# Weight units queued in the order in which their buffer slots come free, in a decoder layer on 8 cores

### What is the reference?

```python
q, k, v, u = split(rms_norm(x) @ w_in)
att = diff_attention(q, k, v)                       # 4 heads, ALiBi
y = gelu(s5_scan(u))                                # complex diagonal scan over time
y = rms_norm(y * sigmoid(y @ w_glu))
x = x + rms_norm(concat([att, y]) @ w_out)
mk, mv = rms_norm(mem) @ w_mk, rms_norm(mem) @ w_mv # 256 memory tokens
x = x + rms_norm(mem_attend(rms_norm(x) @ w_mq, mk, mv) @ w_mo)
x = x + rms_norm((silu(h @ w_gate) * (h @ w_up)) @ w_down)
```

### Which lines change?

Only the order in which the queue issues loads is changed, between the last load of mv 1 and the first of mq. Out 0, out 2, mv 2 and mv 3 are issued ahead of glu, and then glu, out 1 and out 3. Each load keeps its slot and its wait; the order in which the engines use the units stays.

```diff
-        for n in range(RING + 4, UNIT["mq", 0]):
+        for n in range(RING + 4, UNIT["glu", 0]):
+            load_unit(n)
+
+        early = [UNIT["out", 0], UNIT["out", 2], UNIT["mv", 2]] + ([UNIT["mv", 3]] if UNIT["mv", 3] < UNIT["mq", 0] else [])
+        for n in early + [n for n in range(UNIT["glu", 0], UNIT["mq", 0]) if n not in early]:
             load_unit(n)
 
         e.wait_ge(S("scans"), 1)
```

### What did one profiled run look like?

The page is one execution under the profiler, slowest core; times in us unless marked ns, Lnnn a source line. Parts: engine busy times, 40 slices in busy tenths (PEclk is TensorE's granted clock), DMA queues, the critical chain, the costliest instruction groups (busy, mean ns, idle before and its releaser), DMA issues.

```text
span 381.8 us, 7897 instructions; the slowest of 8 cores (370.6 to 381.8 us)
## 1 busy us (share of the span) xinstructions
PE 346.1 (91%) x3413; PEld 317.7 (83%) x3413; DVE 261.5 (68%) x447; ACT 208.7 (55%) x287; POOL 9.2 (2%) x11
## 2 busy tenths in 40 slices
PE   4999999999999999997987988789778999999992
PEld 4999999999998799776987987689776888888871
DVE  1669999436976799715458392822779887888843
ACT  4694424375645672644448324824576677776642
POOL 3000000310000000000000000000000000000000
PEclk9999999699999999998999699789999999999997
DMA  7995233171124610699583079409999999999700
GB/s 210 313 345 181 83 111 113 54 227 57 21 91 139 179 45 0 216 302 283 155 255 114 0 218 325 162 19 318 330 330 333 326 334 338 343 324 330 312 2 29
DMA packets 14155, 75.09 MB, mean 197 GB/s; under 512 B 3500, under 2 KB 3884, under 8 KB 5928
## 3 DMA queue, kind: packets, MB, share of 16 engines
q1 hardware_dynamic: 11232, 71.38, 56.7%
q10 hardware_dynamic: 2568, 2.16, 2.1%
q0 software_dynamic: 320, 1.05, 0.8%
HBM read 73.73 MB, written 0.85 MB: 195 GB/s over the span
## 4 chain that ended last, share of the span: by engine, by line
PE 70%; DVE 11%; DMA 10%; ACT 4%; issue 3%; SPq 1%; DVEq 0%; ACTq 0%
PE pall L1288 13%; PE pall L1290 13%; PE pall L1289 13%; PE pall L1303 12%; DMA ring<-in_w_units 7%; DVE ring_lo L323 4%; DMA ring<-in_w_first 3%; PE pall L1335 2%; ACT w_hi L423 2%; PE pall L1387 2%; PE pall L1318 2%; PE pall L1645 1%; PE pall L1647 1%; PE pall L1394 1%; PE pall L1525 1%
## 5 line engine op out<-in xcount | busy, mean ns | idle before, releaser
L323 DVE TENSOR_TENSOR ring_lo<-ring,w_hi 128x2048 fp32r<-128x2048 f32 x59 | 133.8, 2285 | 42.4 <-ACT w_hi L423 42.2
L423 ACT ACTIVATE w_hi<-ring 128x2048 fp32r<-128x2048 f32 x59 | 111.1, 1908 | 16.2 <-DMA ring<-in_w_units 11.7
L1288 PE MATMUL pall<-w_hi,x_hi 128*68 128x256 f32 (+2 forms) x304 | 86.9, 286 | 3.5 <-DVE ring_lo L323 3.4
L1290 PE MATMUL pall<-w_hi,x_lo 128*68 128x256 f32 (+2 forms) x304 | 86.4, 284 | 0.0
L1289 PE MATMUL pall<-ring_lo,x_hi 128*68 128x256 f32 (+2 forms) x304 | 86.2, 283 | 0.0
L1288 PEld LDWEIGHTS pall<-w_hi,x_hi 128*68 128x68 f32 (+2 forms) x304 | 45.2, 149 | 5.9 <-DVE ring_lo L323 4.0
L1289 PEld LDWEIGHTS pall<-ring_lo,x_hi 128*68 128x68 f32 (+2 forms) x304 | 45.0, 148 | 1.3
L1290 PEld LDWEIGHTS pall<-w_hi,x_lo 128*68 128x68 f32 (+2 forms) x304 | 45.0, 148 | 0.5
L1288 PE MATMUL pall<-w_hi,mn_hi 128*128 128x256 f32 x64 | 20.3, 318 | 3.8 <-DVE ring_lo L323 3.8
L1290 PE MATMUL pall<-w_hi,mn_lo 128*128 128x256 f32 x64 | 19.8, 310 | 0.0
L1289 PE MATMUL pall<-ring_lo,mn_hi 128*128 128x256 f32 x64 | 19.7, 308 | 0.0
(11 more groups left out here) (320 smaller groups left out, 669.6 us busy)
## 6 DMA issues: line engine op xcount, KB each, us to landing
ring<-in_w_units SPq DMA_DIRECT2D x61, 1024.0 KB, 9.9
xn<-in_x_win ACTq DMA_DIRECT2D x2, 516.0 KB, 7.9
xn<-in_x_win SPq DMA_DIRECT2D x2, 516.0 KB, 10.9
m_raw<-in_mem_win SPq DMA_DIRECT2D x1, 1024.0 KB, 22.6
mkT_s<-in_mem_k_cache SPq DMA_DIRECT2D x1, 1024.0 KB, 7.1
mv_s<-in_mem_v_cache SPq DMA_DIRECT2D x1, 1024.0 KB, 10.9
consts<-in_consts SPq DMA_DIRECT2D x1, 640.0 KB, 16.2
ring<-in_w_first SPq DMA_DIRECT2D x2, 256.0 KB, 8.9
```

Source lines behind the costliest of these rows:

```text
L323: e.tensor_tensor(ring_lo[r][:], ring[r][:], high(n)[:].bitcast(F32), ALU.subtract).then_inc(S("w_lo"), 1)
L423: e.activation(high(u)[:], ring[place[u]][:], ACT.Copy).then_inc(S("w_hi_ready"), 1)
L1288: mm(out, x_h, wh[:, cols], start=first, stop=False)
L1290: return mm(out, x_l, wh[:, cols], start=False, stop=last)
```

### How fast was the old version?

| what | value |
|---|---|
| median of 3 runs | 381.69 us (381.06 to 382.3) |
| the profiled execution, its own time | 383.61 us |
| its span, slowest core (7) | 381.8 us |
| spans of the 8 cores | 370.6 to 381.8 us |
| TensorE matmul / VectorE / ScalarE busy | 91% / 68% / 55% of the span |
| chain that ended last | TensorE 70%, VectorE 11%, DMA 10%, ScalarE 4%, issue 3% |

### What did the forecast say?

The prediction took TensorE and what feeds it, not weight arrival, as the bound. Directly zero, indirectly half of 4.24 us: 381.7 - 2.1 = 379.6 us, 8 times in 10 between 376.4 and 382.6 us.

### Did it help?

The edit saved 0.65% of the run time.

The ratio of the time after to the time before is 0.9935, with a 95% interval from 0.991 to 0.9959: about 2.5 us less, of some 382 us. The ratio leaves disturbed executions out; the medians of all 22 executions on each side are 381.83 us after and 383.77 us before. In the profiled execution (379.23 us) the slowest core spans 377.4 us, and the cores lie between 367.5 and 377.4 us.

The account below looks back on a forecast made before the run.

Parts of the forecast that it names:

- The 24.6 us of queue wait do not come off the end: Transfer queue's wait behind the scans: no engine waits for the moved units, so its directly expected saving is zero.
- The stop of 2.71 us read as "instructions arriving late behind weight traffic": TensorE idle 2.71 us with no releaser, in very short matmuls while DMA engines are full; inferred cause: late instructions.
- 2.71 + 1.53 us could go, I count half: TensorE's stop plus slower next half value unit after the clock fell: 4.24 us could go; half counted, 2.1 us.
- The way to the other side: Moved transfers fill about 140 to 158 us; stop and clock loss occur there too, half more than today: about 383.8 us.

### Why the prediction came out as it did

**The main cause.** The change saves time because weight transfers no longer fill the DMA engines while TensorE runs the S5 groups (four runs of very short matmuls on the scans' states), where its next instructions used to come late. On the first chip the stretch from the first filter matmul, where the S5 groups begin, to the first GLU matmul fell from a mean of 15.5 us over the 8 cores (13.1 to 17.8) to 13.0 (12.9 to 13.5), or 2.5 us, as much as the measured 0.65%. From the first GLU matmul to the end the cores took a mean of 192.3 us before and 192.5 after, so nothing was given back later. (The mean span of the two traced executions differs by more, 4.0 us: 1.1 us of it stands already at 117 us, ahead of the first moved load, and 0.5 us in the attention.) The late instructions are on record: in both traces one packet of 16,384 bytes on an instruction queue begins between the stop's place in the second S5 group (ahead of its last 52 matmuls) and the one in the third (ahead of its last 20), a mean of 4.0 us after the former before and 1.8 us with the change, and where TensorE stops in the third group it goes on 1.3 to 1.5 us after that packet's end. With 2 MB of dead transfers (into buffers that nobody reads any more) put back behind output unit 3, and the moved units queued as early as with the change, the stops returned on five of eight cores and the ratio to the kernel before was 1.0015 (0.9953 to 1.0077), where the change alone had 0.9886 (0.9786 to 0.9986) on the same chip; the intervals overlap at their ends.

**"The 24.6 us of queue wait do not come off the end": held.** No engine waited for a transfer between 155 and 210 us in the trace before, on any core. The queue's wait for the scans fell to 2.9 us and the time by 2.5 us, through another mechanism. Earlier arrival by itself gained nothing that was measured: with the two value units alone early, and the DMA engines still full ahead of the stops, the ratio was 0.9997 (0.9946 to 1.0048).

**The stop of 2.71 us read as "instructions arriving late behind weight traffic": an inference then, borne out by runs.** Sixteen more idle matmuls at the program's start, 32 in the profile's count, moved the stop 32 records ahead, from the last 20 to the last 52 short matmuls of the third S5 group. So the stop belongs to a place in the instruction list. That place comes back after 127 or 128 matmul records with as many weight loads, and TensorE goes on 0.9 to 1.6 us after the end of an instruction packet of 16,384 bytes, of which there is one for each such stretch. The Trainium skill, page "Runtime: NRT & Kernel Launch", section "Instruction fetch mechanics", has instructions refilled by DMA in blocks of 256, and calls the cost of crossing into a block "mostly hidden". The trace agrees on the block; on the cost the measurement decides: with full DMA engines, up to 2.71 us were not hidden. That the DMA engines' load decides is shown by the dead traffic, with which the packet began a mean of 3.2 us after the second group's place and not 1.7, and by a count over the 56 cores of seven traces: with a DMA share of 0.9 or more in the 5.3 us ahead of the third group's place, 30 of 34 cores stop in the S5 groups, below it 4 of 22. When the packet was asked for, and behind which others it waits, is in no row. The page "DMA: Bandwidth & Descriptors" of the Trainium skill, section "Queues, rings and completion order", has each DMA engine take turns between queues packet by packet; no run here shows the turns.

**"2.71 + 1.53 us could go, I count half": the step that missed, in size.** The sum took the stop of core 7, 2.71 us, and the lower clock behind it, 1.53 us, and halved them to 2.1 us. In the S5 groups of core 7 all of it went and not half: 17.5 us became 12.9, that is 4.6 us, stop and clock together. Over the cores the S5 stretch gave 2.5 us, because the others had less to lose than core 7 (a mean of 15.5 us beside its 17.5). On core 7 itself the stretch from the first attention value matmul to the first filter matmul rose from 7.9 to 10.8 us: there the stop grew from 0.27 to 1.64 us, with half the matmul rate behind it. The halving had named a slowest core that may be another and stops that may move, but nothing in it gave the factor; that 2.1 us came so near to 2.5 is in part luck.

**The way to the other side (stops where the moved transfers are, with the clock falling behind them): real on single cores, not in the first chip's mean.** The stop inside the attention was not removed: 0.27 to 2.46 us on four of eight cores before, 0.17 to 1.64 us on four of eight after, and 0.70 to 1.81 us on six of eight with the change on the second chip. On average over the cores the attention stretch did not grow on the first chip (8.6 us before, 8.1 after). On the second chip it was 9.3 us with the change, and 8.6 us with the old order and the two value units loaded later still; that a part of the gain is given back there is not excluded.

**What stays open.** The attention's stops end 1.2 to 1.6 us after an instruction packet, like those of the S5 groups; why that packet comes late on some cores and not on others was not tried. The second chip's interval for the change (0.14 to 2.14% less) is too wide to say that the gain is larger there than 0.65%.

### What carries over to other kernels?

A transfer that nobody waits for can still cost time: when the DMA engines are full in a stretch of very short matmuls, TensorE's own instructions come late, and the profile shows it as idle time that ends in "issue", at the same place of the program on every core that has it. Look for such stops, and move bulk loads out of that stretch into an idle one if their buffers are free. Move enough: with the two value units alone, or the two output units alone, the DMA engines stayed full ahead of the stop (a mean share of 0.96 both times), the stops stayed on seven and eight of eight cores, and no gain was measured.

### What did the runs show of the hardware?

The places of the stops are 127 or 128 matmul records with as many weight loads apart, which is close to 256 instructions, and they shift with instructions issued some 170 us earlier. Between the place in the second S5 group and the one in the third one instruction packet of 16,384 bytes begins, 1.2 us after the former at the earliest and 5.3 us at the latest over 56 cores. The profile counts an f32 matmul of the program twice (16 more in the program are 32 more records).

After a stop the granted clock fell on some cores only. Cores 3 and 4 before both stopped for 0.25 and 1.62 us in the S5 groups; their stretches (us, busy times, granted clock, DMA share, GB/s):

```profile
core 3: us, PE busy (x) PEld busy (x) DVE busy (x) ACT busy (x) POOL busy (x), PEclk, DMA share, GB/s
172.00:184.00 12.00, 10.29 (x192) 9.96 (x190) 5.47 (x14) 5.52 (x9) 0.00 (x0) 0.86 0.84 264
...
core 4: us, PE busy (x) PEld busy (x) DVE busy (x) ACT busy (x) POOL busy (x), PEclk, DMA share, GB/s
172.00:184.00 12.00, 10.29 (x205) 9.97 (x204) 6.55 (x16) 7.03 (x11) 0.00 (x0) 1.00 0.79 270
```

From the first filter matmul to the first GLU matmul core 3 took 16.7 us, core 4 15.2 us: with the same stops, the lower clock cost 1.5 us.
